# Order of the first tiles, last stage without GpSimd, and new places for two state tiles

**Profile.** The page is one execution under the profiler, slowest core; times in us unless marked ns, Lnnn a source line. Parts: engine busy times, 40 slices in busy tenths (PEclk is TensorE's granted clock), DMA queues, the critical chain, the costliest instruction groups (busy, mean ns, idle before and its releaser), DMA issues.

```text
span 2674.5 us, 34780 instructions; the slowest of 8 cores (2663.4 to 2674.5 us)
## 1 busy us (share of the span) xinstructions
PE 2610.7 (98%) x14264; PEld 1272.2 (48%) x14264; DVE 1161.5 (43%) x1978; ACT 750.2 (28%) x1306; POOL 290.8 (11%) x406
## 2 busy tenths in 40 slices
PE   7899999999999999999999999999999999999997
PEld 2454444445454544444444444444444454444443
DVE  3332232586852523226732324247665324232376
ACT  2211101354851111125631010133224311101265
POOL 2100000002400000001600000000000000000034
PEclk9899999999999999999999999999999999999998
DMA  8132221034233221231031222111311322222103
GB/s 198 24 52 34 38 39 28 22 49 92 50 61 51 44 33 32 35 53 30 14 59 32 38 38 36 25 25 24 65 33 28 70 40 34 34 37 40 32 9 134
DMA packets 60815, 120.97 MB, mean 45 GB/s; under 512 B 8816, under 2 KB 29424, under 8 KB 60656
## 3 DMA queue, kind: packets, MB, share of 16 engines
q0 software_dynamic: 34560, 92.42, 21.1%
q1 hardware_dynamic: 26096, 26.33, 3.3%
HBM read 197.00 MB, written 11.18 MB: 78 GB/s over the span
## 4 chain that ended last, share of the span: by engine, by line
PE 90%; DVE 7%; ACT 2%; DMA 1%; issue 1%; POOL 0%; SPq 0%; DVEq 0%; ACTq 0%; POOLq 0%
PE ps L496 90%; DVE h L475 2%; DVE scr L468 1%; DVE x L475 1%; ACT L459 1%; DVE x L468 1%; ACT scr L459 0%; DVE scr L475 0%; DMA o_pool_s<-xo 0%; DVE v L1031 0%; DVE v L468 0%; ACT nrs L459 0%; DMA x<-xT 0%; DVE us L475 0%; DVE pb L475 0%
## 5 line engine op out<-in xcount | busy, mean ns | idle before, releaser
L496 PE MATMUL ps<-h,ring 128*128 128x512 bf16 (+1 forms) x9120 | 1713.4, 349 | 17.2 <-DVE h L475 11.9
L496 PEld LDWEIGHTS ps<-h,ring 128*128 128x128 bf16 x9120 | 820.1, 98 | 890.1 <-DVE h L475 23.6
L459 ACT ACTIVATE scr<-ps 128x512 f32<-128x512 f32 (+1 forms) x673 | 356.3, 534 | 1539.7 <-PE ps L496 1526.7
L496 PE MATMUL ps<-hid,ring 128*128 128x512 bf16 (+1 forms) x3840 | 712.5, 347 | 5.0 <-ACT scr L459 2.6
L468 DVE TENSOR_TENSOR hid<-ps,scr 128x512 bf16<-128x512 f32 (+1 forms) x440 | 269.1, 612 | 981.8 <-PE ps L496 976.1
L496 PEld LDWEIGHTS ps<-hid,ring 128*128 128x128 bf16 x3840 | 344.4, 98 | 371.3 <-ACT scr L459 3.6
L475 DVE SCALAR_TENSOR_TENSOR x<-ps,x 128x512 f32<-128x512 f32 (+1 forms) x480 | 283.9, 609 | 282.5 <-PE ps L496 280.1
L516 POOL DMA_DIRECT2D ring<-wts x233 | 123.6, 536 | 2238.8 <-PE ps L496 2160.2
L475 DVE SCALAR_TENSOR_TENSOR h<-x,par,nrs 128x512 bf16<-128x512 f32 (+1 forms) x320 | 226.4, 753 | 65.6 <-ACT nrs L459 65.6
L459 ACT ACTIVATE h<-x 128x512 bf16<-128x512 f32 (+1 forms) x248 | 135.5, 566 | 166.4 <-DVE x L475 115.4
L468 POOL TENSOR_TENSOR x<-x,scr 128x512 f32<-128x512 f32 (+1 forms) x80 | 101.9, 1286 | 80.1 <-DVE scr L475 80.0
(11 more groups left out here) (75 smaller groups left out, 587.5 us busy)
## 6 DMA issues: line engine op xcount, KB each, us to landing
ring<-wts POOLq DMA_DIRECT2D x92, 512.0 KB, 5.1
ring<-wts POOLq DMA_DIRECT2D x64, 256.0 KB, 4.9
ring<-wts POOLq DMA_DIRECT2D x64, 224.0 KB, 4.1
ring<-wts POOLq DMA_DIRECT2D x12, 768.0 KB, 8.7
x<-xT SPq DMA_DIRECT2D x32, 256.0 KB, 5.7
yT<-x SPq DMA_DIRECT2D x32, 256.0 KB, 2.0
ys<-yst SPq DMA_DIRECT2D x32, 68.0 KB, 2.5
pt<-pT POOLq DMA_DIRECT2D x4, 544.0 KB, 16.2
```

Of the source, the lines that this page charges most:

```text
L459: S.op("act", lambda e: e.activation(out=out, in_=in_, func=func, **kw), reads=rd, writes=[out])
L496: ins = e.matmul(ps_ap, l, r, start=st, stop=sp)
```

**Starting point.**

| | us |
|---|---|
| time of the profiled execution | 2676.04 |
| span of its slowest core (core 4) | 2674.5 |
| spans of its cores | 2663.4 to 2674.5 |
| TensorE busy in the span | 2610.7 (98%) |
| VectorE / ScalarE / GpSimd busy | 1161.5 / 750.2 / 290.8 |
| three other executions: lowest, median, highest | 2678.33, 2807.28, 2918.97 |

**Task.**

```python
for i in range(DEPTH):                                   # DEPTH = 2
    x = x + 0.5 * swiglu(rmsnorm(x, norm_ffn[i, 0]), w_ffn_gate_up[i, 0], w_ffn_down[i, 0])
    h = rmsnorm(x, norm_mix[i])
    if i % 2 == 0:   # multi-scale pooling + Conformer convolution, new states of both
        mix, sp, sd = even_mixer(h, pool_states[j], dw_states[j], ...)
    else:            # short gated convolution
        mix, ss = odd_mixer(h, sc_states[j], ...)
    x = x + mix
    x = x + 0.5 * swiglu(rmsnorm(x, norm_ffn[i, 1]), w_ffn_gate_up[i, 1], w_ffn_down[i, 1])
    gate = jax.nn.sigmoid(rmsnorm(x, norm_ple[i]) @ w_ple_gate[i])
    emb = rmsnorm(p[i].astype(x.dtype) @ w_ple_proj[i], norm_ple_proj[i])
    x = x + gate * emb
y = rmsnorm(x, norm_final)
```

**Patch.** It has three parts.

1. In the first stage, blocks 2, 3 and 4 are each run over weight tiles 0 and 1 before the next block, and the other six tiles come after. The norms of blocks 3 and 4 are put on the list after items 14 and 16; before, both after item 16.
2. In the last stage VectorE adds to `X` in place of GpSimd, a square is emitted one item behind its sum and not three, a block's final norm is put on the list after the second item of the next block, and in the small block nothing is put on it. The norms of the last two blocks come behind the last item, the sums of both ahead of all sixteen scalings. A one-column logarithm is added to ScalarE after the small block's last item.
3. `uf` and `xo` hold the new state rows of the sample sequences until they are sent out. The first pair lay at `z3`, where `us2` and `vbq` lie as well. Now `uf0` has 512 bytes of its own, and the others lie over `stp`, over rows already used or behind them.

```diff
-    for i_, o_ in enumerate((z3, z0 + 2 * 15 * NS * 4, z0 + 2 * 15 * NS * 4 + 1024)):
-        UFX.append((alloc(f"uf{i_}", [128, 128], F32, at=o_), alloc(f"xo{i_}", [128, 128], F32, at=o_ + 512)))
+    uf0_off = cur[0]
+    cur[0] += 512
+    st_b = 15 * NS * 4
+    for i_, (o_, o2_) in enumerate(((uf0_off, z0 + 2 * st_b), (z0 + 3 * st_b, z0 + 3 * st_b + 512),
+                                    (z0 + st_b, z0 + st_b + 512))):
+        UFX.append((alloc(f"uf{i_}", [128, 128], F32, at=o_), alloc(f"xo{i_}", [128, 128], F32, at=o2_)))
...
-        pend.append([tag, pet[0] + delay, stats])
+        pend.append([tag, pet[0] + delay, stats, True])
...
-            pend.append([tag, 0.0, mk(c)])
+            pend.append([tag, 0.0, mk(c), False])
...
-                order += [(t, b) for t in range(nt) for b in range(2, NB)]
+                order += [(t, b) for b in range(2, NB) for t in range(2)]
+                order += [(t, b) for t in range(2, nt) for b in range(2, NB)]
...
-                    for b_ in {1: (1,), 12: (2,), 16: (3, 4)}.get(oi, ()):
+                    for b_ in {1: (1,), 12: (2,), 14: (3,), 16: (4,)}.get(oi, ()):
                         push_norm(b_, next_first, H, delay=0.0, split=(b_ == 1), own=True)
...
+        fin = next_g == "norm_final"
+        lag = 1 if fin else 3
...
-                tt("pool", X[:, mo, c0:c0 + n], X[:, mo, c0:c0 + n], t1[:, 0:n], ALU.add)
+                tt("dve" if fin else "pool", X[:, mo, c0:c0 + n], X[:, mo, c0:c0 + n], t1[:, 0:n], ALU.add)
                 sqq.append((mo, b))
-                if len(sqq) > 3:
+                if len(sqq) > lag:
                     square(HID, *sqq.pop(0))
...
-                if b and mo == 3:
-                    push_norm(b - 1, next_g, HID, delay=4.0 if b < NB - 1 else 1.0)
-                tick(2, NB if next_g == "norm_final" else 1)
+                if fin:
+                    if mo == 1 and 0 < b < NB - 1:
+                        push_norm(b - 1, next_g, HID, delay=1.0)
+                    if b == NB - 1 and mo == 7:
+                        act(RC[:, 15:16], RC[:, 0:1], AF.Ln)
+                    tick(2, NB)
+                else:
+                    if b and mo == 3:
+                        push_norm(b - 1, next_g, HID, delay=4.0 if b < NB - 1 else 1.0)
+                    tick(2, 1)
...
-        push_norm(NB - 1, next_g, HID, delay=1.0)
+        if fin:
+            push_norm(NB - 2, next_g, HID)
+            push_norm(NB - 1, next_g, HID)
+            i_ = [i for i, st in enumerate(pend) if st[3]]
+            pend.insert(1, pend.pop(i_[1]))
+        else:
+            push_norm(NB - 1, next_g, HID, delay=1.0)
```

**After the run.** New time over old: 0.992, so faster.

The changed kernel takes 2656.1 us; the ratio to the kernel before is 0.992, 95% interval 0.9907 to 0.9932, so it is 18 to 25 us faster. Its profiled execution has a slowest core of 2654.6 us against 2674.5 us, 19.9 us less. The change is within 2%, inside the range given, and about two thirds of the 31 us that were forecast. (Times here leave out executions that the chip itself disturbed; the others of the kernel before lie at 2677.8 to 2678.3 us in this comparison.)

A forecast was written before the change was run, and what follows sets the result against it. TensorE, busy 98% of the span, was taken to bound the kernel; only its idle places and the clock lost behind them could be won. Gains of 15, 8 and 8 us sum to 31: 2645 us against 2676, range 2634 to 2662.

The forecast's parts named there:

- First stage: Blocks 3 and 4: TensorE's waits of 6.78 and 2.94 us for scalings, and slow-clock matmuls behind them, go; 15 us gained.
- Even mixer: VectorE's 6.00 us wait to write us, TensorE's 5.40 us stand and the slow clock behind go; 8 us gained.
- Last stage: Without scalings and GpSimd's additions in the way, the small block and what follows end near 2666; 8 us gained.
- just holds: Last stage's full blocks: VectorE needs at most 0.69 + 0.6 + 0.75 us an item, within TensorE's 2.16.
- the length of the small block: Last stage: the small block's eight items, about 0.9 us each, run from 2646.39 to near 2653.
- The way to the other side: Last stage's full blocks: VectorE can't follow, TensorE stands 0.6 us in each of 32 items; 2695 us, no separate chance.

**Why the forecast of 31 us came out as 21.**

**What made the kernel faster.** Two of the three parts did, both by closing a gap of TensorE and the slow clock behind it. With the order of the first tiles alone the kernel took 2660.9 us, 12.6 us less than before; with the new places of the state tiles as well 2653.0 us, 7.9 us less again. With the last stage changed too the ratio to the kernel before is 0.992, against 0.9924 without: the third part brought nothing that the times show, and its 8 us are most of what the forecast had too much.

**First stage, forecast 15 us: right.** The prediction added two waits of 6.78 and 2.94 us and the matmuls that ran at a granted clock of 0.50 behind them. In the changed kernel both waits are gone and the clock is 1.00 there. From the 200th to the 400th matmul the slowest core took 52.3 us before and 36.8 after, 15.5 us less. The kernel's time fell by 12.6 us with this part, with an interval of 7 to 18 us that holds both numbers. The cores had not all lost the same: from 110 to 115 us, behind the second wait, the granted clock was 0.50 on the slowest core and 1.00 on four others, and on three of those the 200 matmuls took 49.3 us.

**Even mixer, forecast 8 us: right, and for the reason given.** VectorE had waited 6.00 us to write a tile whose bytes still held rows to be sent. The code of the two kernels that differ by 7.9 us differs in nothing but the places. On the core that was slowest before, the 500 matmuls around the wait (the 3000th to the 3500th) took 69.9 us; in the changed kernel they take 61.9. The core with the shortest wait had needed 62.9 us before, and so won 1.0. The time counts the slowest core, so a wait that hits the cores unequally is worth what it costs the worst of them.

**Last stage, forecast 8 us: wrong, about zero.** Two terms failed.

The first is the sentence that VectorE's 0.69 + 0.6 + 0.75 us an item (gate, sum, scaling; an item is the ten matmuls of one block and one chunk of channels) "just holds" within TensorE's 2.16, so that the full blocks lose nothing. It took one scaling an item, but the list gives two after each while a norm is being spread: 0.66 + 0.66 for the scalings and 1.34 for gate and sum make 2.66 us, and VectorE falls 0.5 us behind at each such item. That by itself would have been harmless, since VectorE catches up in the items without scalings and the kernel's eight PSUM banks give TensorE room: before, VectorE had needed about 3.0 us for such an item, and TensorE waited 0.5 us in all. What made it cost time is a part of the change that the prediction took no account of: the squares follow one item behind and not three. ScalarE has its instructions in a fixed order, so a square that waits for VectorE's sum holds up the gate of the next item, the gate holds up the PSUM bank, and the bank TensorE. ScalarE waited 18.5 us for `X` in the full blocks, 0.9 us before; the full blocks took 57.7 us against 53.8. Part of this is a second effect of the same lag: a norm that is asked for after the second item of the next block has its sums wait for its last square, 1.05 us twice. With the norm asked for two items later that wait is gone, but the full blocks still took 56.9 us; with the squares three behind on top they took 53.1 us, without any idle time of TensorE, and the kernel went from 2657.3 to 2651.0 us. This is shown by one line of code changed between two runs on one chip. Two scalings an item are needed for it too: with one entry of the list behind an item, squares still one behind, TensorE had no wait ahead of the small block (but the norms came late, and that kernel took 2658.5 us).

The second is the length of the small block. The prediction gave its eight items 6.6 us (2646.39 to 2653); they took 10.6, since scalings of the third block still stood in VectorE's queue when it began, TensorE waited 3.0 us, and the clock fell to its lower level behind that (granted clock 0.50, eight matmuls in 1.06 us for 0.61). Keeping new scalings out of the block doesn't clear those that are already late. From the small block's first matmul to the end of the span the sum allowed 19.6 us; it took 25.3, of which the items are 4.0 us too long and the sums, scalings and transfers behind them 1.7. The end still got 2.8 us shorter, which the full blocks gave back with 3.9 us.

**The way to the other side** that the prediction named, VectorE with scalings of 1.2 us unable to follow in the full blocks, 0.6 us of idle time in each of 32 items, came in part: VectorE did fall behind, at 3.9 us and not 19, and its premise of scalings at 1.2 us was wrong. Without GpSimd beside them two scalings take 1.41 us, with it 2.41. With GpSimd adding under the new order the full blocks took 65.8 us against 57.7, so taking GpSimd out was the good half of that part of the change, worth 8.1 us in this order of the squares.

The Trainium skill, page "SBUF — State Buffer", section "Who interferes with whom", says that a VectorE instruction with two SBUF inputs contends with a GpSimd instruction that reads SBUF. The traces agree: scalings and additions slow each other (1.2 and 1.64 us side by side; the scaling 0.75 us without GpSimd, the addition 1.27 us with no instruction of VectorE beside it). Which of the two stood still, and for how long, the rows don't show.

**What to carry to other kernels.**

When two engines hand a tile on, see what stands behind the receiver's instruction in its own queue: a consumer that is emitted too close behind a producer that falls behind stalls everything after it. A lag of three items cost nothing here in the full blocks, and in the last block it can be shortened. Check an engine's budget for the worst item, not the mean one, and ask how many items of slack the buffers leave. Buffers that wait to be sent out should lie where nobody writes soon: a transfer of 64 KB took 5.3 to 11.4 us to land here in the four traces of the mixer that were read.

**What the runs showed of the hardware beyond the forecast.**

A scaling (128x512, f32, two SBUF tiles as inputs) took 1.2 us on VectorE beside GpSimd's additions and 0.75 us without them. For an item with two scalings, two of 1.2 us beside an addition on GpSimd (2.41 us) cost VectorE more than two undisturbed ones and the addition itself (1.41 + 0.69 = 2.10 us).

In the small block TensorE stood idle for 1.92 us, ran ten matmuls and stood idle for 1.08 us; the granted clock was 0.60 from 2632.55 to 2634.54 us and 0.50 from there to 2638. Two single gaps of 1.05 us in the full blocks didn't lower it (1.00 throughout). In the first stage of the kernel before, after waits of 6.78 and 2.94 us, the clock from 100 to 104 us was 0.50 or 0.51 on each of the cores, and from 110 to 115 us 1.00 on four of them, 0.50 on two and 0.56 and 0.68 on the others: the same program, and a different loss by core.
